# The last stage of a two-block model: queries, choice of experts and experts in one block, with an expert's row added by VectorE every fourth time

### What does this kernel compute?

```python
def peer_ffn(h, wq, sub_keys, u_table, v_table):
    q = (hf @ wq).reshape(t, PEER_HEADS, 2, PEER_HALF)
    sc = jnp.einsum('thpd,hpnd->thpn', q, sub_keys).astype(jnp.float32)
    top_v, top_i = lax.top_k(sc, PEER_TOPK)
    ...
    best_v, best_pos = lax.top_k(cand, PEER_TOPK)
    expert_id = jnp.take_along_axis(cand_id, best_pos, axis=-1)
    gate = jax.nn.softmax(best_v, axis=-1)
    ...
        u = jnp.take(u_table, eb, axis=0)
        act = jax.nn.gelu(jnp.einsum('phkd,pd->phk', u, xb).astype(jnp.float32), approximate=False)
        wgt = (gb * act).astype(v_table.dtype)
        return jnp.einsum('phk,phkd->pd', wgt, jnp.take(v_table, eb, axis=0))
...
x = x + peer_ffn(rmsnorm_2(x, norm_ffn_w[l]), ...)
return rmsnorm_2(x, norm_final_w)
```

### What does the change do?

The two blocks become one, with no barrier between them. Before the experts VectorE picks keys for tile 0 alone; ScalarE stores the scores of tiles 1 to 3 (`late`). The first `SOON` = 4 gathers may start once the choice of the first half tile is there and the weights are split, the others once all scores are computed (`scores_done`); the ids are read in place, without a copy by GpSimd. The work on experts goes in 256 rounds of 2 rows: round h does the dot products of group h and the weights of group h - 1. `timetable` spreads 7 choices and 12 late picks over the rounds, one item every 9 rounds, and `between()` runs one round after most of their steps. Every fourth row is no longer multiplied by TensorE: VectorE adds weight times row to the tokens with one `scalar_tensor_tensor` of 128x1024. There are 12 row buffers instead of 16, in space that the queries no longer need. All loops of this part are written out.

```diff
-ROWS = 16
-GROUP = 4
...
+ROWS = 12
+SOON = 4
+GROUP = 2
 PART = PH // 2
+EVERY = 4
 PARTS = TT * 2
-EARLY = TT - 1
+PER_PART = PART * TOPK
+ROUNDS = TT * SLOTS // GROUP
+GROUPS_TILE = SLOTS // GROUP
+CHOICE_STEPS, LATE_STEPS = 8, 4
 LATE = 4
...
-    def vector_late(self, dve, step, n, scratch):
+    def vector_late(self, dve, step, t, n, scratch, between):
...
-        best_16(dve, step, LATE, lambda r: self.late[:, n * LATE + r, :], lambda r: left[:, r, :],
-                lambda r: self.top_v[:, EARLY, n * LATE + r, :], lambda r: self.late_i[:, r, :])
-        step(dve.tensor_copy(self.top_f[:, EARLY, columns, :], self.late_i[:, :, :]))
+        best_16(dve, step, LATE, lambda r: self.late[:, t - 1, n * LATE + r, :], lambda r: left[:, r, :],
+                lambda r: self.top_v[:, t, n * LATE + r, :], lambda r: self.late_i[:, r, :], between)
+        step(dve.tensor_copy(self.top_f[:, t, columns, :], self.late_i[:, :, :]))
 
...
-def best_16(dve, step, n, values, left, out_v, out_i, hold=None):
-
-
+def best_16(dve, step, n, values, left, out_v, out_i, between):
     for pick in range(2):
         of = values if pick == 0 else left
         eight = slice(8 * pick, 8 * pick + 8)
-        if hold is not None:
-            dve.sem_inc(hold, 1)
         for r in range(n):
             last = dve.max(out_v(r)[:, eight], of(r))
         step(last)
-        if hold is not None:
-            dve.sem_inc(hold, 1)
+        between()
         for r in range(n):
             last = dve.max_index(out_i(r)[:, eight], out_v(r)[:, eight], of(r))
         if pick == 0:
             for r in range(n):
                 last = dve.match_replace(left(r), out_v(r)[:, eight], values(r), NEG)
         step(last)
-
-
-def cross_out_peer_in(m, o_ch, h_tok, choice):
+        between()
+
+
+def timetable():
+
+    work = [("choice", 1)]
+    for t in range(1, TT):
+        work += [("late", t, 0), ("late", t, 1), ("choice", 2 * t), ("late", t, 2), ("late", t, 3), ("choice", 2 * t + 1)]
+    turns, h = [], 0
+    for n, item in enumerate(work):
+        while h < 4 + 9 * n:
+            turns.append(None)
+            h += 1
+        turns.append(item)
+        h += CHOICE_STEPS if item[0] == "choice" else LATE_STEPS
+    return turns + [None] * (ROUNDS + 3 - h)
+
+
+def peer(m, o_ch):
+
...
-        rms = RootMean(m, c, "peer_norm", 85.5, 2)
+        sc = m.at(56, "peer_sc", [P, RING, KEYS])
+        sc2 = m.at(58, "peer_sc2", [P, 2, KEYS])
+        top_i = m.at(59, "peer_top_i", [P, 2, TOPK], U32)
+        keys = m.at(60, "peer_keys", [P, HP, KEYS])
+        q = m.at(68, "peer_q", [P, RING, SEQ])
+        gain = m.at(76, "peer_gain", [P, D])
+        first_scratch = [m.at(76 + 4 * n, f"peer_scratch{n}", [P, PART * TOPK * TOPK]) for n in range(3)]
+        rms = RootMean(m, c, "peer_norm", 89.5, 2)
         out = PlainOut(m, c, "xa_out", DT, o_ch, None, h, lambda k: m.col("norm_ffn", k), rms, h_tok)
+        experts = Experts(m, c, h_tok, choice)
+        scratch = [m.ring[:, n, :] for n in range(3)]
...
+        ORDER = []
+        for x in range(HP + 1):
+            ORDER += [("q", x)] if x < HP else []
+            ORDER += [("s", x - 1)] if x >= 1 else []
+        turns = timetable()
...
+            sp.wait_ge(m.w_split, all_units)
+            experts.sync(sp)
...
             split_weights(m, pool, DT + HP)
+            for j in range(TT * SLOTS):
+                if j == SOON:
+                    pool.wait_ge(scores_done, HP)
+                experts.gpsimd(pool, j)
...
+            pe.wait_ge(scores_read, HP)
+            for step_no in range(ROUNDS + 3):
+                experts.tensor(pe)
...
+            for item in turns:
+                if item is None:
+                    experts.scalar(act)
+                elif item[0] == "late":
+                    for n in range(LATE_STEPS):
+                        experts.scalar(act)
+                else:
+                    for n in range(4):
+                        experts.scalar(act)
+                    choice.scalar(act, item[1])
+                    for n in range(CHOICE_STEPS - 4):
+                        experts.scalar(act)
...
+            alone = lambda: None
+            for p in range(HP // 2):
+                s = (2 * p) % RING
+                dve.wait_ge(scores_read, 2 * p + 2)
+                best_16(dve, step, 2, lambda r: sc[:, s + r, :], lambda r: sc2[:, r, :],
+                        lambda r: choice.top_v[:, 0, 2 * p + r, :], lambda r: top_i[:, r, :], alone)
+                dve.sem_inc(sc_free, 2)
+                step(dve.tensor_copy(choice.top_f[:, 0, 2 * p:2 * p + 2, :], top_i[:, :, :]))
+                if p == HP // 4 - 1:
+                    choice.vector(dve, step, 0, [x[:, :] for x in first_scratch], alone)
             choice.vector_gates(dve, step, 0)
+            dve.wait_ge(m.w_split, all_units)
+            between = lambda: experts.vector(dve, step)
+            for item in turns:
+                if item is None:
+                    between()
+                elif item[0] == "late":
+                    choice.vector_late(dve, step, item[1], item[2], scratch[1][:, 0:LATE * KEYS], between)
+                else:
+                    choice.vector(dve, step, item[1], scratch, between)
+                    choice.vector_gates(dve, step, item[1])
             m.keep(step)
...
+def added(j):
+
+    return j % EVERY == EVERY - 1, j // EVERY
+
+
+class Experts:
+
+
...
+        places = [90 + 8 * n for n in range(10)] + [60, 68]
+        self.rows = [m.at(kb, f"peer_row{n}", [P, 2 * D]) for n, kb in enumerate(places)]
+        self.diag = m.at(170, "peer_diag", [P, 2 * GROUP, P])
...
+    def gpsimd(self, pool, j):
+        t, slot = divmod(j, SLOTS)
+        if slot % PER_PART == 0:
+            pool.wait_ge(self.choice.ids_ready, 2 * t + slot // PER_PART + 1)
+        if j >= ROWS:
+            here, before = added(j - ROWS)
+            if here:
+                pool.wait_ge(self.row_added, before + 1)
+            else:
+                pool.wait_ge(self.row_used, j - ROWS - before + 1)
+        pool.indirect_dma_start(self.rows[j % ROWS][:, :], None, self.m.ins["peer_uv"],
+                                bass.IndirectOffsetOnAxis(ap=self.choice.ids[:, t, slot:slot + 1], axis=0))\
+            .then_inc(self.loaded[j % ROWS], 16)
+
+    def vector(self, dve, step):
+        h = self.dve_at
+        self.dve_at += 1
+        if h >= GROUPS_TILE + 1 and h % GROUPS_TILE == 1:
+            self.vector_sum(dve, step, h // GROUPS_TILE - 1)
+        if h >= GROUPS_TILE + 2 and h % GROUPS_TILE == 2:
+            self.vector_last(dve, h // GROUPS_TILE - 1)
+        if 1 <= h <= ROUNDS:
+            g = h - 1
+            t, first = divmod(g * GROUP, SLOTS)
+            dve.wait_ge(self.acts_ready, g + 1)
+            dve.tensor_tensor(self.weight[:, g % 4, :], self.acts[:, g % 4, :],
+                              self.choice.gates[:, t, first:first + GROUP], ALU.mult).then_inc(self.weight_ready, 1)
+        if h < ROUNDS:
+            for r in range(GROUP):
+                j = h * GROUP + r
+                s = j % ROWS
+                dve.wait_ge(self.loaded[s], 16 * (j // ROWS + 1))
+                dot = dve.tensor_tensor_reduce(self.rows[s][:, 0:D], self.rows[s][:, 0:D], self.h_tok[:, j // SLOTS, :],
+                                               1.0, 0.0, ALU.mult, ALU.add, self.dots[:, h % 4, r:r + 1])
+            dot.then_inc(self.dots_ready, 1)
+        if 1 <= h <= ROUNDS:
+            j = h * GROUP - 1
+            here, before = added(j)
+            if here:
+                dve.wait_ge(self.weight_ready, h)
+                if before > 0:
+                    dve.wait_ge(self.row_added, before)
+                tok = self.m.resid[:, j // SLOTS, :]
+                dve.scalar_tensor_tensor(tok, self.rows[j % ROWS][:, D:], self.weight[:, (h - 1) % 4, GROUP - 1:GROUP], tok,
+                                         ALU.mult, ALU.add).then_inc(self.row_added, 1)
+
...
+
         m, st = self.m, self.stat
-        dve.wait_ge(self.row_used, ROWS + SLOTS * (t + 1))
+        dve.wait_ge(self.row_added, added(SLOTS * (t + 1))[1])
+        dve.wait_ge(self.row_used, SLOTS * (t + 1) - added(SLOTS * (t + 1))[1])
         for half in range(2):
             here = m.resid[:, t, half * 512:(half + 1) * 512]
...
+    def scalar(self, act):
+        h = self.act_at
+        self.act_at += 1
+        if 1 <= h <= ROUNDS:
+            g = h - 1
+            act.wait_ge(self.weight_ready, g + 1)
+            for r in range(GROUP):
+                j = g * GROUP + r
+                here, before = added(j)
+                if here:
+                    continue
+                n = j - before
+                if n >= 2 * GROUP:
+                    act.wait_ge(self.row_used, n - 2 * GROUP + 1)
+                act.activation(self.diag[:, n % (2 * GROUP), :], self.m.ident[:, :], ACT.Copy,
```

(139 more changed lines are left out.)

138 lines of the change are left out of this document (8 added, 130 removed).

### What did one profiled run look like?

One profiled execution on the slowest core, in us unless ns is written; L12 is line 12 of the kernel. 1 busy time (PEld: TensorE's weight loads), 2 busy tenths in 40 slices (PEclk: granted clock), 3 DMA queues, 4 the chain that ended last, 5 costly groups with the idle time before them and its releaser, 6 DMA issues. The chain is left out here.

```text
span 2967.0 us, 30627 instructions
## 1 busy us (share of the span) xinstructions
PE 2428.2 (82%) x9128; PEld 1594.9 (54%) x9128; DVE 1591.2 (54%) x3290; ACT 641.4 (22%) x1623; POOL 1526.7 (51%) x1089
## 2 busy tenths in 40 slices
PE   8999689997899979598799477776868687777776
PEld 6887567786778649487478233332323233333332
DVE  1266793325324558630228575757575665657554
ACT  2111333215321310222322111212111121112111
POOL 6776546680467530466266445454545454554552
PEclk9999889997899979799899689898989898898999
DMA  3332002230122200023121699999999999999997
GB/s 132 92 93 84 1 1 78 78 100 8 51 79 91 71 1 1 8 93 119 43 94 57 263 421 422 422 422 417 422 422 422 421 404 422 422 422 412 422 422 299
DMA packets 103710, 641.78 MB, mean 216 GB/s; under 512 B 12608, under 2 KB 12992, under 8 KB 37952
## 3 DMA queue, kind: packets, MB, share of 16 engines
q0 software_dynamic: 73728, 536.90, 43.6%
q1 hardware_dynamic: 29888, 103.72, 11.2%
HBM read 638.48 MB, written 2.10 MB: 216 GB/s over the span
## 5 line engine op out<-in xcount | busy, mean ns | idle before, releaser
L2844 PE MATMUL bank<-peer_rows,peer_diag 128*128 128x512 f32 x2048 | 977.5, 637 | 314.4 <-ACT peer_diag L2821 309.8
L2844 PEld LDWEIGHTS bank<-peer_rows,peer_diag 128*128 128x128 f32 x2048 | 408.9, 204 | 883.7 <-issue 494.2
L2782 DVE CUSTOM_DVE_ANT_0 peer_rows<-peer_rows,peer_h_tok 128x1024 f32<-128x1024 f32 x512 | 620.5, 1225 | 443.1 <-DMA peer_rows<-in_peer_uv,peer_at 429.8
L2767 POOL DMA_INDIRECT peer_rows<-in_peer_uv,peer_at x512 | 608.2, 1188 | 287.7 <-issue 112.3
L206 POOL TENSOR_TENSOR w_parts<-ring,zero 128x1024 fp32r<-128x1024 f32 x164 | 310.8, 1895 | 337.9 <-PE bank L283 129.4
L209 POOL TENSOR_TENSOR w_parts<-ring,w_parts 128x1024 fp32r<-128x1024 f32 x164 | 399.0, 2433 | 30.0 <-POOL w_parts L206 30.0
L2814 ACT ACTIVATE peer_acts<-peer_dots 128x4 f32<-128x4 f32 x128 | 26.3, 205 | 934.6 <-DVE peer_dots L2782 934.6
L2757 POOL COPY peer_at<-peer_ids 128x4 uint32 x128 | 39.4, 308 | 328.3 <-PE bank L2844 327.1
L2821 ACT ACTIVATE peer_diag<-ident,peer_weight 128x128 f32<-128x128 f32 x512 | 163.9, 390 | 46.7 <-DVE peer_weight L2787 45.0
L259 PE MATMUL bank<-ssm_h_high,w_parts 128*128 128x512 f32 x512 | 158.1, 390 | 0.8 <-DVEq L642 0.8
L259 PEld LDWEIGHTS bank<-ssm_h_high,w_parts 128*128 128x128 f32 x512 | 96.2, 188 | 21.0 <-DVEq L642 1.0
(11 more groups left out here) (557 smaller groups left out, 3798.1 us busy)
## 6 DMA issues: line engine op xcount, KB each, us to landing
ring<-in_weights SPq DMA_DIRECT2D x180, 512.0 KB, 3.5
peer_rows<-in_peer_uv,peer_at POOLq DMA_INDIRECT x512
resid<-in_x SPq DMA_DIRECT2D x1, 2048.0 KB
out<-resid SPq DMA_DIRECT2D x4, 512.0 KB, 7.7
xa_mem<-in_mem SPq DMA_DIRECT2D x1, 1024.0 KB, 4.9
peer_keys<-in_peer_keys SPq DMA_DIRECT2D x1, 1024.0 KB
ssm_o_gain<-in_rows SPq DMA_DIRECT2D x1, 512.0 KB, 3.3
att_o_gain<-in_rows SPq DMA_DIRECT2D x1, 512.0 KB
```

Source lines behind the costliest of these rows:

```text
L2767: pool.indirect_dma_start(rows[:, s, :], None, ins["peer_uv"], bass.IndirectOffsetOnAxis(ap=at[:, g, r:r + 1], axis=0))\
L2782: dot = dve.tensor_tensor_reduce(rows[:, s, 0:D], rows[:, s, 0:D], h_tok[:, t, :], 1.0, 0.0, ALU.mult, ALU.add, dots[:, g, r:r + 1])
L2844: mm = pe.matmul(m.banks[2 * t + half][:, :], diag[:, s % (2 * GROUP), :], rows[:, s, D + half * 512:D + (half + 1) * 512], start=False, s ...
```

### How fast was the old version?

| | |
|---|---|
| median of 3 runs | 2969.45 us (2968.84 to 2969.95) |
| the profiled execution, its own time | 2968.68 us |
| its span in the trace | 2967.0 us |
| PE / DVE / ACT / POOL busy | 2428.2 / 1591.2 / 641.4 / 1526.7 us |
| indirect DMA (the gathers) | 536.90 MB of 641.78 MB |

### Faster or slower?

The kernel now needs 1.3% less time.

The changed kernel takes 2929.64 us (median of 4 runs, 2928.18 to 2934.24) against 2969.14 us for the kernel before in the same comparison: ratio 0.9872, 95% interval 0.9855 to 0.9889, so 33 to 43 us faster. The profiled execution has a span of 2932.5 us (before 2967.0 us), 34.5 us less; it was the slowest of the four, at 2934.24 us.

The account below looks back on a forecast made before the run. The prediction took the gathers' DMA at 422 GB/s to bound the experts' stage: 22 + 10 = 32 us of earlier start, less about 6 us for full buffers, tail unchanged, 2969 - 26 = 2943 us, range 2926 to 2980 us.

Parts of the forecast that it names:

- The main cause: Experts' stage: gathers bound the time at 422 GB/s, the change moves the same bytes, and only their start moves.
- four rows, as predicted (10 us): Start of the gathers: four rows, 10 us of DMA, already there when the main gathers start.
- The start was put at 32 us earlier: Main gathers near 1637 us against near 1659 us, plus four early rows: 22 + 10 = 32 us, all on the path.
- near 1637 us: Ahead of the experts: main gathers start with the last scores, near 1637 us.
- for a first wait on full buffers: Start of the experts' stage: about 6 us of the 32 us gain taken back.
- The tail was left as it was: End of the kernel: no change in time counted.
- 3.5 us for a round of two rows: VectorE, experts' rounds: four dot products, an added row, two small weight products and waits, 3.5 us a round.
- The strongest way to the other side: Written-out rounds cost 4.1 us, VectorE bounds 171 rounds: 50 us lost, about 2990 us; slower in all given 0.14.
- VectorE's picks ahead of the barrier: Kernel before: VectorE picks keys alone until about 1650 us, first megabytes after 1655 us, gathers' start near 1659 us.
- nine rounds with a choice: Experts' stage: choices of 18.5 us alone overrun the DMA by about 7 us, which 12 buffers should absorb.
- The added rows: VectorE, experts' rounds: an added row of about 1.28 us per two rounds, counted within VectorE's load.

### Why was the prediction right?

It said 2943 us, within 2926 to 2980 us; measured were 2929.6 us. The mechanism was right, and several of its sizes were not; part of their errors cancelled. Point by point:

**The main cause, as predicted: the gathers start earlier, and they set the time.** 537 MB of expert rows pass at 422 GB/s before and after. The first gather is issued at 1620.8 us instead of 1658.4 us, 37.6 us earlier. In spans this adds up: 37.6 us earlier, 8.0 us given back between first gather and last row (1297.9 instead of 1289.9 us), 4.9 us less behind the last row, which makes 34.5 us, the difference of the two profiled spans (the medians differ by 39.5 us). The profiled execution of the changed kernel was the slowest of its four, and its stages ahead of the first query matmul, which vary by up to 5.5 us between profiles without an edit there, ended 2.2 us later than in the kernel before (1528.5 against 1526.4 us); that hides as much of the earlier start. The proof is the changed kernel with the start of before: with the picks of tiles 1 and 2 in front and all gathers held until VectorE was through with them, it took 2966.6 us against 2969.6 us, although all the rest of the change was kept.

**What the start is made of.** Without gathers ahead of the last scores the kernel took 2939.8 us, 10.1 us more: four rows, as predicted (10 us). With the picks of tiles 1 and 2 in front, but early gathers, it took 2944.8 us, 15.2 us more, since the DMA engines stood idle for 14 us with all 12 buffers full. With those picks in front and, besides, every gather held until they were done, it took 2966.6 us, 37.0 us more than the changed kernel. Undone in this order, some 15 of the 37 us are the place of the picks, and 22 more are gathers that wait for picks they do not need.

**Terms that were mis-sized.** The start was put at 32 us earlier; it is 37.6. The prediction took the end of the scores, "near 1637 us", over from the kernel before, where it is 1636.2 us, but it moved to 1630.4 us. The kernel before had TensorE wait for ScalarE at the first column of queries, since ScalarE gave the signal that its buffers were free only behind its own work on the norm. First query matmul of the kernel before, then of the changed one:

```profile
1531.55 0.77 PE L259 MATMUL bank<-peer_h_high,w_parts 128*128 128x512 f32 x1 [5.17 <-ACTq L2653]
```
```profile
1528.55 0.48 PE L259 MATMUL bank<-peer_h_high,w_parts 128*128 128x512 f32 x1
```

The 5.17 us of idle time are gone, and with them some 5 us of matmuls at a granted clock of 0.50, the lower level (1.2 GHz), right behind them (0.63 us for one instead of 0.39 us); in the changed kernel the clock is 1.00 there. From the first query matmul to the last scores it took 101.9 us instead of 104.7 us. The two together are 8.0 us, of which the later end of the stages ahead took 2.2 us back. The new code waits for a buffer only from the fifth column on:

```diff
-                        pe.wait_ge(q_copied, i * RING + (x + 1))
...
+                    if x >= RING:
+                        pe.wait_ge(q_copied, x - RING + 1)
```

That wait stood in the trace, in the line of idle time of the query matmuls, and the prediction passed it by.

The 6 us taken back "for a first wait on full buffers" did not occur: the DMA share is 1.02 and 1.01 from 1640 to 1660 us, and VectorE began its first dot product at 1635.7 us, 15 us after the first gather was issued, where 12 buffers hold 30 us. In their place, and unforeseen, 8 us were lost over the stage. The tail was left as it was and became 4.9 us shorter, as the last batch is two rows, not four: behind the last dot product's start TensorE ends after 5.2 us (2918.7 to 2923.9 us) instead of 9.5 us, and after 5.9 us with both of the last two rows on TensorE. From 2943 us, 5.6 us for the start, 6 us for the buffers and 4.9 us for the tail go off, and 8.0 us for the stage come on: 2934.5 us, the time of the profiled execution (2934.2 us). That the forecast missed by 13 us and not by 21 is owed to the unforeseen 8 us.

**VectorE's load, rightly judged as no bound, but put too high.** The forecast was 3.5 us for a round of two rows. At the start, two rounds of the changed kernel without picks or a choice in them begin at 1638.4 and 1641.1 us and end at 1644.7 us: 2.7 us without and 3.6 us with an added row, 3.15 us on average. The strongest way to the other side, 4.1 us a round, was far off: VectorE waited 262.7 us for rows to land. Two readings were off without harm. VectorE's picks ahead of the barrier were said to last until about 1650 us; their last operation ends at 1655.4 us, and the start of the gathers, 1659 us, was right all the same. And nine rounds with a choice were said to overrun the DMA's time by 7 us, where the forecast's own terms (9 * 3.5 + 18.5 against 44.7 us) give 5.3 us.

**The added rows were not the reason, as the prediction's silence on them implied; it counted them as a cost alone.** With every row on TensorE the kernel took 2933.0 us, 3.3 us more than the changed kernel, and their intervals overlap (ratios 0.9865 to 0.9898 and 0.9855 to 0.9889).

**What stays open: the 8 us given back.** At the end of the changed kernel the DMA share is 0.06, one engine of 16, for some 12 us before the last row lands; in the kernel before some 4 us pass at 0.10. The loss is 5 to 9 us in the other runs of the changed kernel whose gathers never stopped (1294.7 to 1298.9 us from first gather to last row, against 1289.9 us). Two causes were tried and do not make the lone stretch. Writing out the loops of the kernel before cost 2.9 us (2971.5 against 2968.6 us; by the interval 0.3 to 6 us) and left the end as it was, and 0.13 MB more instructions in the changed kernel made its stage 1.0 us longer: instruction fetches may account for some 3 of the 8 us, not for the lone engine. And with every row on TensorE the last 10 us passed at 0.06 as well, so it is not the added rows. That 12 buffers instead of 16, or buffers freed in another order, let one engine fall behind was not tried.

### What carries over to other kernels?

Where a stage is bound by the DMA, ask first when its first transfer starts and what it really needs: here only the ids of the first rows, while the kernel waited for picks that were due only 128 rows of 2.5 us later. Buffers hide a late consumer only for as long as they last: 12 buffers of 2.5 us held 30 us, and the 14 us of delay beyond cost their full length. Rows taken off an engine that had idle time brought nothing clear of noise; look, too, at signals like "buffer is free" that an engine gives only after other work.

### What did the runs show of the hardware that was not expected?

**One DMA engine ends alone.** From about 2906 to 2918 us of the changed kernel the DMA share is 0.06 and 27 GB/s are moved, a sixteenth of 422: one engine works while 15 are done, and the rows' dot products still begin 2.47 us apart. So here the pace of landing rows is that of the slowest engine. A share summed over all engines does not show this until the others are through. By the Trainium skill, DMA: Bandwidth & Descriptors, section "Why a DMA increments its semaphore by 16 and not by 1", the engines of one transfer finish independently and only the full count says that all data has landed; the trace agrees, with one engine busy 12 us behind the others.

**Less work, slower clock.** With a quarter of the rows off TensorE the granted clock in mid-stage was 0.84 (2000 to 2600 us) instead of 0.95 with all rows on TensorE in the same rounds of two; it was 0.89 in the kernel before, with all rows on TensorE in groups of four, so the amount of work is not all that counts. These are means between two levels, 0.50 (1.2 GHz) and 1.00 (2.4 GHz). One matmul took 726 ns instead of 629 ns. So 25% fewer matmuls freed only 11% of its busy time (874.9 against 984.6 us). The Trainium skill, TensorE: Matmul & The Clock Gate, says in Part 1 that the clock has two levels and follows how busy the array has been lately; the trace agrees: in windows of 4 us the changed kernel has 0.50 at 1656 us and 1.00 at 1664 and 1668 us, and the mean fell with the work.

**VectorE and GpSimd take turns.** During the first choice, with GpSimd still splitting weights, one product of two 128x1024 operands on VectorE took 3.35 us, against 1.22 us in the experts' stage. From the timeline of the changed kernel, GpSimd's split, and VectorE's product:

```profile
1606.04 3.20 POOL L209 TENSOR_TENSOR w_parts<-ring,w_parts 128x1024 fp32r<-128x1024 f32 x1 [0.18 <-POOL w_parts L206]
```
```profile
1606.98 3.35 DVE L2521 TENSOR_TENSOR peer_scratch<-peer_scratch,peer_top_f 128x1024 f32<-128x1024 f32 x1
```

GpSimd's operation ends at 1609.24 us, VectorE's 1.09 us later, as if it had stood still until then. The Trainium skill, SBUF — State Buffer, section "SBUF: two separate sides", describes the port pair that both engines use as an exclusive lock, held for a whole instruction, also between a VectorE operation with two inputs in SBUF and a GpSimd operation that reads SBUF; the trace agrees, with the 1.09 us above. Here it cost nothing, since the ids were ready at 1612.4 us and GpSimd came to the gathers at 1620.8 us.
